# A PEER layer kernel: 112 candidate sums in place of 256, bf16 one-hots, re-timed lists of steps, and expert_v's matmuls three steps behind expert_u's

### Which function is being tuned?

```python
q = (xt @ w_q).reshape(N, 8, 2, 128)
s = einsum('nhpc,pkc->nhpk', q, sub_keys)
s_half, i_half = top_k(s, 16)                      # each half: 16 of 128
cand = s_half[:, :, 0, :, None] + s_half[:, :, 1, None, :]   # 16 x 16 sums
top_s, top_c = top_k(cand.reshape(N, 8, 256), 16)
i1 = take_along_axis(i_half[:, :, 0], top_c // 16)
i2 = take_along_axis(i_half[:, :, 1], top_c % 16)
gate = softmax(top_s)
h = einsum('td,tkd->tk', x, expert_u[i1 * 128 + i2])
y = einsum('tk,tkd->td', gelu(h) * gate, expert_v[i1 * 128 + i2])
```

### What was edited?

The candidates become 112 sums: for the 4 best of the first half all 16 of the second, and for the other 12 the 4 best of the second. The place in this list is decoded into two places by five small POOL operations and three small DVE ones, spread over 1024 elements by ACT, and compared and multiplied on DVE in bf16; the two POOL multiplications go. Tops of 16 are taken two at a time, in alternation. Fronts 2 to 7 start at steps 26, 86, 146, 206, 266, 326 (before: 17, 81, 145, 209, 273, 337); front 1 stays. Gate groups start where the front has ended, the first group of a step stands ahead of the expert_u matmuls (PE) and of the Gelu (ACT), the second behind. The back's pieces take steps that the front leaves free. The expert_v matmuls of step m run in step m + 3.

```diff
-        scr = [sb(f"scr{i}", [128, 256]) for i in range(2)]
-        cand = sb("cand", [128, 2, 16, 16])
+        scr = [sb(f"scr{i}", [128, 128]) for i in range(2)]
+        cand = sb("cand", [128, 2, 112])
         v16 = [sb(f"v16_{i}", [128, 2, 2, 16]) for i in range(2)]
...
-        i16f = sb("i16f", [128, 2, 2, 16])
-        oh = [sb(f"oh{i}", [128, 2, 16, 16]) for i in range(2)]
-        isel = [sb(f"isel{i}", [128, 2, 8, 16], BF16) for i in range(2)]
+        dec = [sb(f"dec{i}", [128, 2, 16]) for i in range(3)]
+        ab = sb("ab", [128, 2, 2, 16])
+        i16b = [sb(f"i16b{i}", [128, 2, 2, 16], BF16) for i in range(2)]
+        tabx = sb("tabx", [128, 4, 16, 16], BF16)
+        oh = sb("oh", [128, 4, 16, 16], BF16)
+        isel = sb("isel", [128, 2, 2, 8, 16], BF16)
...
+        FRONT_BASE = [-200, -34]
+        for B in range(2, NBLK):
+            FRONT_BASE.append(max(64 * (B - 2) + 4, FRONT_BASE[-1] + 60))
         def front_base(B):
-            return 64 * (B - 2) + 17 if B > 1 else (-200, -34)[B]
+            return FRONT_BASE[B]
         def back_base(b):
             return 64 * (b + 1)
         def chunk_step(j):
-            return 8 + 6 * j
+            return 6 + 6 * j
+        FRONT_BANK = {front_base(B) + p for B in range(1, NBLK) for p in [3, 5, 59] + [chunk_step(j) for j in range(8)]}
+        def back_steps(b):
+            out = []
+            n = back_base(b) + 4
+            for k in range(12):
+                n += 2
+                while any(m in FRONT_BANK for m in (n - 1, n, n + 1)):
+                    n += 1
+                out.append(n)
+            return out[:6], out[6:]
+        BACK = [back_steps(b) for b in range(NBLK)]
...
-            return 64 * (b - 1) + max(29 + 35 * g // 64 if b == 1 else 17 + 47 * g // 64, g + 2)
+            first = front_base(b) + 64 - 64 * (b - 1)
+            return 64 * (b - 1) + max(first + (64 - first) * g // 64, g + 2)
...
-                    if n >= 2 and n - 2 + NU < NSTEP:
-                        load_v(n - 2 + NU)
+                    if n >= 3 and n - 3 + NU < NSTEP:
+                        load_v(n - 3 + NU)
...
-                        pool.wait_ge(s_top, top_at(q) + 20)
-                        pool.tensor_tensor(out=cand[:], in0=bc(v16[q % 2][:, :, 0, :].unsqueeze(3), [128, 2, 16, 16]),
-                                           in1=bc(v16[q % 2][:, :, 1, :].unsqueeze(2), [128, 2, 16, 16]), op=ALU.add).then_inc(s_cand, 1)
+                        v = v16[q % 2]
+                        pool.wait_ge(s_half, 20 * (q + 1))
+                        if q >= 2:
+                            pool.wait_ge(s_e, 3 * (q - 2) + 2)
+                        pool.tensor_copy(out=i16b[q % 2][:], in_=i16[q % 2][:]).then_inc(s_i16b, 1)
+                        if q:
+                            pool.wait_ge(s_ct, 13 * q)
+                        pool.tensor_tensor(out=cand[:, :, 0:64].rearrange("p t (a b) -> p t a b", b=16), in0=bc(v[:, :, 0, 0:4].unsqueeze(3), [128, 2, 4, 16]),
+                                           in1=bc(v[:, :, 1, :].unsqueeze(2), [128, 2, 4, 16]), op=ALU.add).then_inc(s_cand, 1)
+                        pool.tensor_tensor(out=cand[:, :, 64:112].rearrange("p t (a b) -> p t a b", b=4), in0=bc(v[:, :, 0, 4:16].unsqueeze(3), [128, 2, 12, 4]),
+                                           in1=bc(v[:, :, 1, 0:4].unsqueeze(2), [128, 2, 12, 4]), op=ALU.add).then_inc(s_cand, 1)
                         yield front_base(B) + chunk_step(j) + 5
-                        for half in range(2):
-                            pool.wait_ge(s_top, cand_at(q) + 14 + half)
-                            pool.tensor_tensor(out=oh[half][:], in0=oh[half][:], in1=bc(i16f[:, :, half, :].unsqueeze(2), [128, 2, 16, 16]),
-                                               op=ALU.mult).then_inc(s_sel, 1)
+                        pool.wait_ge(s_ct, 13 * (q + 1))
+                        if q:
+                            pool.wait_ge(s_tabx, q)
+                        pool.tensor_copy(out=dec[0][:], in_=tc[:]).then_inc(s_ab, 1)
+                        pool.tensor_scalar(out=dec[1][:], in0=ab[:, :, 0, :], scalar1=4.0, scalar2=12.0, op0=ALU.min, op1=ALU.mult).then_inc(s_ab, 1)
+                        pool.tensor_scalar(out=dec[2][:], in0=ab[:, :, 0, :], scalar1=4.0, scalar2=None, op0=ALU.mult).then_inc(s_ab, 1)
+                        pool.wait_ge(s_ab, 5 * q + 2)
+                        pool.tensor_tensor(out=dec[0][:], in0=dec[0][:], in1=dec[1][:], op=ALU.subtract).then_inc(s_ab, 1)
+                        pool.wait_ge(s_ab, 5 * q + 4)
+                        pool.tensor_tensor(out=ab[:, :, 1, :], in0=dec[0][:], in1=dec[2][:], op=ALU.subtract).then_inc(s_ab, 1)
...
+                def top16_pair(src, vout, iout, s, at, brk):
+                    n = src[0].shape[-1]
+                    for i in range(2):
+                        dve.max(out=vout[i][:, 0:8], in_=src[i]).then_inc(s, 1)
+                    for i in range(2):
+                        dve.wait_ge(s, at + 1 + i)
+                        dve.max_index(out=iout[i][:, 0:8], in_max=vout[i][:, 0:8], in_values=src[i]).then_inc(s, 1)
+                    for i in range(2):
+                        dve.match_replace(out=scr[i][:, 0:n], in_to_replace=vout[i][:, 0:8], in_values=src[i], imm_value=-1e30).then_inc(s, 1)
+                    if brk is not None:
+                        yield brk
+                    for i in range(2):
+                        dve.wait_ge(s, at + 5 + i)
+                        dve.max(out=vout[i][:, 8:16], in_=scr[i][:, 0:n]).then_inc(s, 1)
+                    for i in range(2):
+                        dve.wait_ge(s, at + 7 + i)
+                        dve.max_index(out=iout[i][:, 8:16], in_max=vout[i][:, 8:16], in_values=scr[i][:, 0:n]).then_inc(s, 1)
...
+                        base = front_base(B) + chunk_step(j)
                         if j < 8:
...
+                            v, ix, sc = v16[q % 2], i16[q % 2], sch[q % 2]
+                            yield base + 1
+                            dve.wait_ge(s_sch, q + 1)
+                            if q >= 2:
+                                dve.wait_ge(s_i16b, q - 1)
+                                dve.wait_ge(s_cand, 2 * (q - 1))
+                            yield from top16_pair([sc[:, 0, i, :] for i in range(2)], [v[:, 0, i, :] for i in range(2)], [ix[:, 0, i, :] for i in range(2)],
+                                                  s_half, 20 * q, None)
+                            yield base + 2
+                            yield from top16_pair([sc[:, 1, i, :] for i in range(2)], [v[:, 1, i, :] for i in range(2)], [ix[:, 1, i, :] for i in range(2)],
+                                                  s_half, 20 * q + 10, base + 3)
                         if j:
-                            yield front_base(B) + chunk_step(j) + (2 if j < 8 else 0)
-                            dve.wait_ge(s_sel, 2 * q)
+                            r = q - 1
+                            yield base + 3
+                            dve.wait_ge(s_tabx, r + 1)
+                            dve.tensor_tensor(out=oh[:], in0=tabx[:], in1=bc(iota[:, 0:16].unsqueeze(1).unsqueeze(1), [128, 4, 16, 16]), op=ALU.is_equal).then_inc(s_e, 1)
+                            yield base + 4
+                            dve.wait_ge(s_e, 3 * r + 1)
+                            dve.wait_ge(s_i16b, r + 1)
+                            dve.tensor_tensor(out=oh[:], in0=oh[:], in1=bc(i16b[r % 2][:].rearrange("p t s a -> p (t s) a").unsqueeze(2), [128, 4, 16, 16]),
+                                              op=ALU.mult).then_inc(s_e, 1)
                             if j == 1 and B:
                                 dve.wait_ge(s_it, B)
+                            dve.wait_ge(s_e, 3 * r + 2)
                             with nc.allow_low_precision(reason="a sum with one term up to 127, exact in bf16"):
-                                for half in range(2):
-                                    dve.reduce_sum(out=isel[half][:, :, j - 1, :], in_=oh[half][:], axis=AX.X).then_inc(s_top, 1)
+                                dve.reduce_sum(out=isel[:].rearrange("p t s h k -> p (t s) h k")[:, :, j - 1, :], in_=oh[:], axis=AX.X).then_inc(s_e, 1)
                         if j < 8:
...
+                            yield base + 5
+                            dve.wait_ge(s_cand, 2 * (q + 1))
+                            if q:
+                                dve.wait_ge(s_ab, 5 * q)
+                            yield from top16_pair([cand[:, i, :] for i in range(2)], [ts[:, i, j, :] for i in range(2)], [tc[:, i, :] for i in range(2)],
+                                                  s_ct, 13 * q, None)
+                            dve.wait_ge(s_ct, 13 * q + 10)
+                            dve.tensor_single_scalar(out=tab[:, 0, :, :], in_=tc[:], scalar=4, op=ALU.logical_shift_right).then_inc(s_ct, 1)
```

(93 more changed lines are left out.)

57 lines of the change are left out of this document (15 added, 42 removed).

### What did one profiled run look like?

One profiled execution on the slowest core, in us unless ns is written; L12 is line 12 of the kernel. 1 busy time (PEld: TensorE's weight loads), 2 busy tenths in 40 slices (PEclk: granted clock), 3 DMA queues, 4 the chain that ended last, 5 costly groups with the idle time before them and its releaser, 6 DMA issues.

```text
span 3779.2 us, 69048 instructions; the slowest of 8 cores (3751.0 to 3779.2 us)
## 1 busy us (share of the span) xinstructions
PE 2871.2 (76%) x21476; PEld 1939.3 (51%) x21476; DVE 2252.4 (60%) x5603; ACT 1723.9 (46%) x2440; POOL 584.1 (15%) x759
## 2 busy tenths in 40 slices
PE   3696686673123977798888888888888888889996
PEld 1354565562012644565655565565556556556663
DVE  5343543442858756757866884785687588544222
ACT  1344531111067255555636645663663665476221
POOL 5332014331212200101110110111011011000000
PEclk9898857886555988999999999999999999999997
DMA  7997856875643854676776677687667758668884
GB/s 128 166 141 137 175 122 146 184 185 129 134 89 83 278 178 148 206 246 199 264 241 224 212 255 236 204 259 234 226 213 256 238 190 278 219 226 273 284 293 147
DMA packets 215152, 760.20 MB, mean 201 GB/s; under 512 B 24576, under 2 KB 38784, under 8 KB 212752
## 3 DMA queue, kind: packets, MB, share of 16 engines
q1 hardware_dynamic: 203024, 674.33, 55.1%
q0 software_dynamic: 11776, 81.44, 15.1%
HBM read 799.03 MB, written 105.12 MB: 239 GB/s over the span
## 4 chain that ended last, share of the span: by engine, by line
PE 34%; DVE 21%; issue 9%; ACT 9%; DMA 2%; DVEq 1%; POOL 1%; ACTq 0%; SPq 0%; POOLq 0%
PE ps_y L1481 14%; PE ps_h L1459 13%; DVE av L1265 3%; PE ps_g L1469 2%; ACT ohB L1366 2%; DVE scr L1164 2%; DVE ohA L1271 2%; PE ps_x L1397 2%; ACT G L1353 2%; DVE i L1163 2%; DMA h1f<-h1d 2%; ACT gl L1347 1%; PE ps_x L1437 1%; DVE v L1166 1%; DVE i L1168 1%
## 5 line engine op out<-in xcount | busy, mean ns | idle before, releaser
L1481 PE MATMUL ps_y<-Vt,av 128*128 128x512 bf16 x4096 | 1019.4, 394 | 50.3 <-DVE h L1258 49.5
L1459 PE MATMUL ps_h<-xn2T,Ut 128*128 128x256 bf16 x8192 | 996.7, 276 | 1.0 <-ACT gl L1347 0.4
L1459 PEld LDWEIGHTS ps_h<-xn2T,Ut 128*128 128x128 bf16 x8192 | 812.5, 99 | 222.4 <-issue 20.8
L1265 DVE TENSOR_TENSOR av<-gl,G 128x512 bf16<-128x512 f32 x512 | 405.7, 796 | 724.8 <-ACT gl L1347 717.0
L1347 ACT ACTIVATE gl<-ps_h 128x512 f32<-128x512 f32 x512 | 304.0, 594 | 811.0 <-PE ps_h L1459 799.7
L1481 PEld LDWEIGHTS ps_y<-Vt,av 128*128 128x128 bf16 x4096 | 397.6, 101 | 464.1 <-issue 106.2
L1469 PE MATMUL ps_g<-ohB,ohA 128*128 128x128 bf16 x2048 | 212.9, 231 | 373.8 <-ACT G L1353 364.8
L1353 ACT ACTIVATE G<-ps_g 128x512 bf16<-128x512 f32 x512 | 317.7, 620 | 110.6 <-PE ps_g L1469 109.3
L1469 PEld LDWEIGHTS ps_g<-ohB,ohA 128*128 128x128 bf16 x2048 | 152.5, 102 | 417.7 <-issue 410.1
L1365 ACT ACTIVATE gex<-idxT 128x1024 bf16<-128x1024 bf16 x256 | 269.5, 1053 | 187.8 <-DVE ohA L1274 187.3
L1117 POOL TENSOR_TENSOR oh<-oh,i16f 128x512 f32<-128x512 f32 x128 | 199.7, 1579 | 753.0 <-DVE oh L1207 753.0
(11 more groups left out here) (190 smaller groups left out, 3166.7 us busy)
## 6 DMA issues: line engine op xcount, KB each, us to landing
Ut<-euvb SPq DMA_DIRECT2D x512, 512.0 KB, 5.0
Vt<-euvb SPq DMA_DIRECT2D x512, 512.0 KB, 4.7
euvb<-euv POOLq DMA_DIRECT2D x64, 1024.0 KB, 13.9
Wq<-wqb SPq DMA_DIRECT2D x64, 512.0 KB, 6.1
xt<-xh SPq DMA_DIRECT2D x32, 512.0 KB, 15.4
od<-o_sb SPq DMA_DIRECT2D x48, 260.0 KB, 4.9
o<-od SPq DMA_DIRECT2D x16, 780.0 KB, 10.7
xr<-xh SPq DMA_DIRECT2D x16, 512.0 KB, 11.0
```

The costliest lines, as they stand in the source:

```text
L1265: dve.tensor_tensor(out=av[n % 4][:].rearrange("p e (g t) -> p e g t", t=4), in0=gl[n % 3][:].rearrange("p e (g t) -> p e g t", t=4), in1= ...
L1459: mm = pe.matmul(ps_h[n % 2][:, e, :], lhsT=Ut[n % NU][:, e, c, :], rhs=xn2T[b % 3][:, c, :], start=(c == 0), stop=(c == 7))
L1481: mm = pe.matmul(ps_y[tt][:, hf * 512:(hf + 1) * 512], lhsT=av[m % 4][:, e, tt * 128:(tt + 1) * 128], rhs=Vt[m % NU][:, e, hf * 512:(hf + ...
```

### How fast was the old version?

| what | before |
|---|---|
| time, median of 3 | 3793.8 us (3791.58 to 3799.91) |
| the profiled execution's own time | 3780.8 us |
| its span, slowest of 8 cores | 3779.2 us (all: 3751.0 to 3779.2) |
| busy: PE, DVE, ACT, POOL | 2871.2, 2252.4, 1723.9, 584.1 us |
| expert_u matmuls, first and last start | 1228.9 and 3722.4 us, 512 steps |
| front 0: starts of the candidate sums, heads 3 and 4 | 982.41 and 997.53 us |
| POOL `oh` multiplication, 128x512 f32, x128 | 1579 ns each |
| ACT `ohA`, `gex`, `ohB`, 128x1024 bf16 | 1047, 1053, 1045 ns each |
| ACT `G`, 128x512; ACT `gl` (Gelu), 128x512 | 620, 594 ns each |
| DVE `ohA` comparison and multiplication, 128x1024 bf16 | 758, 704 ns each |

### What happened to the run time?

Run time went down by 4.2%.

| what | before | after |
|---|---|---|
| time, median of the runs compared | 3793.6 us | 3625.7 us (3617.0 to 3664.9) |
| ratio after to before | | 0.9575, 95% interval 0.9502 to 0.9648 |
| slowest core's span in the profiled execution | 3779.2 us | 3663.4 us (all: 3597.5 to 3663.4) |
| busy: PE, DVE, ACT, POOL (slowest core) | 2871.2, 2252.4, 1723.9, 584.1 us | 2877.6, 2005.5, 1789.7, 542.2 us |
| core 1: first to last expert_u matmul | 2495.5 us | 2345.1 us |

In the profiled execution cores 4 to 7 had a lower clock, 0.886 against 0.899, and took 33 us longer than cores 0 to 3. So, where I compare traces, it is core 1 of each kernel. The steps gave 150 us on it and the stretch from the first candidate sum to the steps 19. Its span fell by less, 152 us, as the part ahead of the first candidate sum ended 15 us later in this execution (934.8 us, before 920.1).

The account below looks back on a forecast made before the run. PE was taken to set the pace in the 512 steps, with holes where it waits for ACT to empty the gate bank. Gains of 130 + 15 + 24 - 5 = 164 us gave 3630 us, range 3550 to 3735.

Parts of the forecast that it names:

- in the steps this is slack: DVE in the 512 steps: busy 247 of 350 us, so its lighter passes were counted as no gain there.
- The gate groups' order: PE's wait for ACT's gate bank copy in the steps: 1.1 of 1.9 us saved per wait, counted as 130 us.
- The third step of lag and the back's free steps: In the 512 steps: expert_v a step later and the back in free steps, together 15 us gained.
- Front 0: DVE's stretch before the steps: 1.5 us shorter passes and 1.5 us less waiting for POOL a head, 24 us.
- The lead steps: Lead steps: ACT's added spreads of 1.05 us cost some 5 us.
- the 40 us stay: PE's wait for the output sum at block ends, 40 us of 1800 us in mid-loop, was to stay unchanged.
- Passes read by their durations: DVE's ten candidate passes a head: about 0.42 us each falls to about 0.27 us, 1.5 us a head.
- The rival's 3810 us: ACT and DVE hold PE at the first gate group; about 450 steps lose 0.3 us net; slower 0.06.
- The prediction's equality of the bf16 and f32 forms: DVE's heads: the bf16 comparison and multiplication cost what the two f32 comparisons did.

### Why the time came out as predicted, and the prediction's steps did not

The predicted 3630 us and its range, 3550 to 3735, held the measured 3626 us. The reason given for most of it did not hold, and that the sum came so close is luck. It counted 145 us for the new order of the gate groups, the third step of lag and the new lists, which brought 14 us while the heads were the old ones; and it counted nothing in the 512 steps for lighter heads, without which almost nothing is gained.

**The main cause.** The change made the kernel 168 us faster (3794 to 3626) mainly because its heads take less time on DVE. With all of the change but the heads the kernel took 3780 us, 14 less than before; adding the heads took off another 154. Most of that is the alternation of two tops of 16: with the tops taken one by one, and all else as changed, the kernel took 3726 us, 100 more. Next comes the length of the candidate list: with the passes over 256 again it took 3684 us, 58 more. The two were undone one at a time, so that they add up to 158 us, about the 154, may be partly chance. POOL's two multiplications a head, added back on data that nobody needs, cost nothing (3626 us). That DVE's time is what counts shows in the loop of 512 steps on one core: with the passes over 256 DVE was busy 75 us more in it and the loop was 60 us longer; with the tops one by one it was 84 and 90 us.

The heads don't bring the 168 us by themselves. Put alone into the kernel before they gave 62 to 78 us (3716 us). There the gate groups' new order was missing, which is worth 45 us beside the new heads, and PE waited 43 us of 1800 for a bank that the back's old steps hold beside the heads' new ones.

**The step that failed: "in the steps this is slack".** The prediction took DVE's load in the 512 steps for slack, as DVE was busy 247 of 350 us in mid-loop. Such an average doesn't show who waits behind whom on a queue that runs in order. The one-hots of a gate group stand on DVE behind the passes of a head from the step before. ACT's spread of `gex` waits until DVE has used the last one, ACT's copy of the gate bank stands behind that spread, and PE waits for the copy. The view of waits names only the last link, ACT. Its next line was the sign to read (before, slowest core, 1400 to 3200 us):

```profile
ACT gex L1365 <- DVE ohA L1274: 170.6, 80, 7.6
```

With the new heads alone, and the order and the lists as before, this wait fell from 169.5 to 69.4 us on core 1, and PE's wait for the copy from 203.5 to 161.2 us.

**The gate groups' order: counted as 130 us.** It is worth 45 us in the changed kernel (3671 us with the order put back), and together with the new lists and the third step it was worth 14 us while the heads were the old ones. The prediction took 1.1 of 1.9 us off each wait of PE for the copy, more than half. In 1800 us of mid-loop on core 1 that wait was 203.5 us before, 177.3 with all of the change but the heads, and 134.9 with the whole change, a third less. ACT has the length of expert_u's matmuls for its copy, as predicted, but it can use it only if DVE hasn't made it late. With the old heads, ACT's wait for DVE rose to 236.9 us of 1800 us, where the kernel before has 169.5 us on the same core: PE's idle time in the 512 steps fell by 34 us (342 to 308) while its busy time rose by 21 (2153.5 to 2174.6, for the same matmuls), and 13 us of the loop remained as gain.

**The third step of lag and the back's free steps: 15 us.** The lag of two in its place gives 3616 us, so the lag is worth nothing measurable. The new starts of the fronts and gate groups are worth 16 us (3642 us without them). The rule for the back's steps was not put alone into the kernel before. In the changed kernel it avoids a collision in the shared bank that moving the heads by two steps would make: with all old lists the kernel took 3689 us, 47 more than with the old starts alone, and 48.8 us of waiting of a head's matmuls for a back piece stand in its trace.

**Front 0: 24 us, from 3 us a head.** A head's period fell by 4.2 us, from 15.1 to 10.9 us. The prediction's 3 us were 1.5 us for shorter passes and 1.5 us of waiting for POOL's multiplications. With the passes over 256 again a head takes 1.2 us more. The 1.5 us of waiting between heads were never there: before, DVE's sums of the one-hots start at 980.59 us, as soon as the pass ahead of them ends; DVE waited for POOL only once, 2.4 us at the end of the front. The alternation, which the prediction doesn't price at all, is 3.4 us. The two make 4.6 us, so the rest of a head costs some 0.4 us more than before.

**The lead steps: 5 us back, for ACT's added spreads.** On core 1 front 0 itself became 34 us shorter, counted from the first candidate sum to ACT's first spread for a gate group, but the steps started only 19 us sooner after that sum. Of the 15 us between, 12.8 are one wait of ACT for a load, `h1f` for front 1. On all eight cores it took 12.8 to 16.6 us; before, ACT waited 1.9 us at most there. The prediction had no term for it. What the added spreads of 1.06 us cost in the lead steps stays open; beside that wait some 2 us are left on this core.

**The block ends: "the 40 us stay".** The prediction left PE's waits for the output sum as they were. PE's wait for the sum into `h` fell from 39.6 to 10.6 us on the slowest core (on core 1 from 48.2 to 10.6). On core 1 it is 16.4 us with the new heads alone and 23.3 us with all but the heads, so each of the two shortens it, probably through the queue on DVE in which that sum stands; the lag has no part in it (11.7 us with the lag of two).

**Passes read by their durations.** The prediction read the passes by their mean duration, 285 ns, when three of five cost that and a gap. The 7 of 50 us in which DVE was idle in front 0 were not waiting for POOL, but mostly 0.1 us gaps between passes that wait for each other. The Trainium skill, on the page "VectorE: DVE Perf Modes", section "The DRAIN you can't avoid", says of eight tensor copies in a row that a semaphore after each costs nothing extra. For these short passes the traces agree only where the pass waited for is not the one right ahead: 0.20 us from start to start then, and 0.38 to 0.40 us where it is. The same page of the Trainium skill, section "Rules for kernel authors", advises for chained operations to keep down their count, not the semaphores. Here the count of passes and of waits stayed the same, and the kernel is 100 us faster with another order of them.

**The rival's 3810 us.** The prediction's way to the other side has some 450 steps that lose 0.3 us more than is saved. That is 135 us on top of 3794, less the 34 us of its other terms: some 3895 us, not 3810. No row shows the 450 or the 0.3, and no such loss came.

**What stays open.** Whether the old place of POOL's multiplications, beside which one `av` took 1.76 us before, cost anything was not tried. That the bf16 form of comparison and multiplication by itself brings nothing is read from the traces alone: 2.6 us on DVE a head before (1.29 and 1.26), 2.7 us after (0.67, 0.84 and 1.22). The prediction's equality of the bf16 and f32 forms leans on a row that shows only the f32 one, 688 ns; two of these are 1.38 us, and the bf16 comparison and multiplication on the same engine, elsewhere in the kernel before, are 0.76 and 0.70 us.

### What carries over to other kernels?

Where a chain of short dependent passes on DVE stands in a kernel, look at the starts in the timeline, not at the mean durations; if two such chains are independent, take them in alternation. An engine that is busy 70% of the time can still set the pace when every engine walks the same steps in order: follow a wait back through the engine that it names, until an engine is found that waits for nothing. Before a piece of a list is moved, look at what else holds the bank that it uses. When a stage gets shorter, look for the loads that its length had hidden.

### What did the runs show of the hardware?

- DVE passes over 128 elements that don't wait for the pass right ahead start 0.20 us apart although each is shown with 0.28 us; one that waits for it starts 0.38 to 0.40 us after it. I had taken both for about 0.28 us.
- PE ran the same matmuls of the 512 steps in different busy times: 2153.5 us before at a mean granted clock of 0.95, 2120.6 us after at 0.97. Less idle time did not always go with that: with all of the change but the heads PE was idle 34 us less than before and busy 2174.6 us at 0.95.
- POOL's multiplication of 128x512 f32 ran 1579 ns before and 1307 ns in another place and in place on one buffer, and `av` on DVE 797 and 708 ns in these kernels. Whether the place or the operands made the difference was not tried.
